# Layer 1's modulation moved from TensorE to VectorE in a two-layer trunk, with its second opening in another order

## The chip, the cores and the metric

The kernel runs on one core of a Trainium2 chip. The metric is the device time of one execution in microseconds (us). The core's engines run each its own queue in order: TensorE (PE, matrix multiplication), VectorE (DVE), ScalarE (ACT), GpSimd (POOL) and SyncE (SP, which here issues loads). They meet through semaphores.

## The reference

The trunk has two layers. In each, a condition c (one for the 512 latent tokens, c_ctx for the 256 context tokens) is turned into shift, scale and gate; the tokens are normalised, scaled and shifted, projected, and sent through four mixers whose outputs are merged by sigmoid gates.

```python
for l in range(DEPTH):                       # DEPTH = 2, D_MODEL = 1024
    mod_lat = (jax.nn.silu(c) @ w_ada[l] + b_ada[l])[:, None, :]
    mod_ctx = jax.nn.silu(c_ctx) @ w_ada[l] + b_ada[l]
    u_c, gate_c = adaln_modulate(h_ctx, mod_ctx)     # layer_norm(h) * (1 + scale) + shift, gate
    u_x, gate_x = adaln_modulate(h_lat, mod_lat)
    pc = split_proj(u_c @ w_in[l])
    px = split_proj(u_x @ w_in[l])
    ...                                              # gated DeltaNet, Hyena, GQA, differential attention
    out_x = merge_branches((ya_x, yb_x, yc_x, yd_x), px['merge'], w_br[l], w_out[l])
    new_lat = post_norm(h_lat, gate_x * out_x, ln_g[l], ln_b[l])
    if want_ctx:                                     # layer 0 only
        ...                                          # the same for the context tokens
    h_lat = new_lat

def merge_branches(ys, merge_logits, w_br, w_out):
    proj = jnp.einsum('blnw,nwd->blnd', jnp.stack(ys, axis=-2), w_br)
    g = jax.nn.sigmoid(merge_logits.reshape(*merge_logits.shape[:-1], N_BRANCH, D_MODEL))
    return jnp.sum(g * proj, axis=-2) @ w_out
```

## The kernel before

All arithmetic is float32. A weight product is three matmuls (`mm3`, L1012 to L1014) of a high and a low half of each operand. Weights come in pieces of 128x1024 (512 KB) through one stream: SyncE loads a piece into the ring `raw` of three, ScalarE makes its high half `whi` (L1775), POOL the low half `wlo` (L973), TensorE uses both. `pieces_used` in ScalarE's code is where the next split stands in its queue.

A layer runs these stages: the opening, the projection and scan of the gated DeltaNet (GDN), merge 0, Hyena, merge 1, grouped attention, merge 2, differential attention, merge 3, output projection. In layer 0 a tile has 768 tokens (latent and context), in layer 1 mostly 512.

A **merge** multiplies each of four feature blocks j of a mixer's output with a Silu of its projected gate, y_j, and then takes the branch matmuls. TensorE makes five projections (`project`), of which j=0 to 3 feed the Silus and the fifth a sigmoid. ScalarE does a split and Silu j for each (`t_sil`), then seven sigmoids of the gate logits (`t_sg`). VectorE makes `t_yv`, its high half `t_b_hi` and residue `t_b_lo`. TensorE then wants all four y's (`mg_y`) and does p = 0 to 3, two output blocks dd each; VectorE multiplies them by the sigmoids.

An **opening** is written out by hand, as a list of steps that all engines follow in that order (`opening(l)`). For layer 1 the steps are: `ada a, q`, one of four pieces of `w_ada` for group a (six groups of 512 outputs), two matmuls 2x512 with both conditions (L1152); `turn`, the transposes that put a group's row into `t_mod` by features; `sum`, `nrm` and `gain`, the end of layer 0's post norm of a token tile (evacuation, normalising by `t_wmv`, gain and bias, in part by POOL); `stat`, the layer's own statistics of a tile (`t_mv`) and its store to `h1`, on ScalarE's queue (L1927); `unit`, the normalising of that tile in place; `tap`, `blk` and `put`, the spectrum of Hyena's filter (`t_sd`, `t_sd_ctx`, `t_hstage`); and `u a`, one of eight feature blocks: six transposes on TensorE, scale and shift on ScalarE, high half and residue on VectorE. All six units stand ahead of the first u, and unit 0 waits for the six stores of `h1`, whose tiles it overwrites.

The output projection of layer 0 runs in two halves h; its list (`projecting(l)`) has `nrm` and `gain` of tiles 0 to 2 within the second half.

## Time and profile before

| | |
|---|---|
| three runs, median | 2758.19 us (2753.03 to 2763.46) |
| span of the profiled execution | 2761.2 us, first to last instruction |
| busy share of the span | PE 95%, PEld (weight loads) 82%, VectorE 56%, ScalarE 34%, POOL 20% |
| chain that ended last | PE 84%, VectorE 8%, ScalarE 3%, issue 2%, DMA 2% |
| mean granted TensorE clock | 0.985 of full speed |
| DMA | 251 MB, mean 91 GB/s |

The page gives no time of the profiled execution other than its span, which stands 0.1% above the median. In 40 equal slices of the span TensorE is busy for nine tenths or more in 35; the first has seven, and the 2nd, the 24th (1588 to 1657 us), the 26th and the 40th have eight. The second opening lies at 1559 to 1656 us. In the merges that the change touches the first Silu starts at 820.87 and 1089.39 (layer 0, n=1 and 2) and at 2194.71 and 2400.61 (layer 1). In the rows below a timeline row reads: start, duration, engine, line, operation, written tile <- read tiles, shapes, count, and in brackets the idle time of that engine just before and what ended it.

### The profile page before, as it was taken

What the parts mean: (1) busy time and instruction counts of PE and PEld (TensorE: products, weight loads), DVE (VectorE), ACT (ScalarE), POOL (GpSimd) and SP (SyncE); (2) the same over time, 40 slices, a digit from 0 to 9 for tenths busy, and PEclk for the clock granted to TensorE, in tenths of its full rate; (3) what the DMA queues carried; (4) which work ended last, traced back from release to release, by engine and by line L of the source; (5) the groups of instructions that cost most, each with busy time, mean ns of one, the idle gap of its engine ahead of it and who ended that gap; (6) DMA issues with size and microseconds to landing.
All of it is one profiled execution on the core that took longest, in us unless ns stands there. A gap on an engine that the chain in (4) does not pass through costs nothing.

```text
span 2761.2 us, 50245 instructions
## 1 busy us (share of the span) xinstructions
PE 2632.7 (95%) x21342; PEld 2268.3 (82%) x21342; DVE 1542.8 (56%) x2752; ACT 947.1 (34%) x1498; POOL 560.8 (20%) x232
## 2 busy tenths in 40 slices
PE   7899999999999999999999989899999999999998
PEld 1399888899999999997897538888778788888776
DVE  5755777427654443434647764668738643352656
ACT  0335333322322343224532233443343334433541
POOL 0122000120113211321023502200131132242032
PEclk9999999999999999999999999999999999999999
DMA  7421000332222112220134552100153331332033
GB/s 251 160 75 48 16 30 24 110 117 97 81 89 90 61 54 102 79 91 33 34 120 150 192 197 78 47 26 26 42 181 109 113 106 53 109 115 69 24 122 115
DMA packets 95165, 250.97 MB, mean 91 GB/s; under 512 B 11010, under 2 KB 32516, under 8 KB 94432
## 3 DMA queue, kind: packets, MB, share of 16 engines
q1 hardware_dynamic: 84170, 219.56, 23.9%
q10 hardware_dynamic: 10774, 28.19, 2.9%
q8 instruction: 171, 2.80, 0.4%
q14 instruction: 50, 0.41, 0.0%
HBM read 205.12 MB, written 35.26 MB: 87 GB/s over the span
## 4 chain that ended last, share of the span: by engine, by line
PE 84%; DVE 8%; ACT 3%; issue 2%; DMA 2%; SPq 0%; ACTq 0%; DVEq 0%
PE ps L1012 19%; PE ps L1014 19%; PE ps L1013 19%; PE ps L1020 6%; PE ps L1029 3%; PE ps L1041 2%; PE ps L1638 2%; PE ps L1152 2%; PE ps L1669 2%; PE ps L1652 2%; PE ps L1666 2%; PE ps L1198 1%; DVE t_gcv L2366 1%; PE ps L1106 1%; DMA t_raw<-in_w_ada 1%
## 5 line engine op out<-in xcount | busy, mean ns | idle before, releaser
L973 POOL TENSOR_TENSOR t_wlo<-t_raw,t_whi 128x1024 fp32r<-128x1024 f32 x217 | 534.1, 2462 | 2125.9 <-ACT t_whi L1775 2125.8
L1012 PE MATMUL ps<-t_u_hi,t_whi 128*128 128x384 f32 (+1 forms) x2368 | 845.5, 357 | 17.6 <-ACT t_oT L1846 6.7
L1014 PE MATMUL ps<-t_u_hi,t_wlo 128*128 128x384 f32 (+1 forms) x2368 | 825.9, 349 | 0.0
L1013 PE MATMUL ps<-t_u_lo,t_whi 128*128 128x384 f32 (+1 forms) x2368 | 825.1, 348 | 0.0
L1775 ACT ACTIVATE t_whi<-t_raw 128x1024 fp32r<-128x1024 f32 x235 | 248.3, 1057 | 773.9 <-PE ps L1014 704.7
L1012 PEld LDWEIGHTS ps<-t_u_hi,t_whi 128*128 128x128 f32 x2368 | 445.8, 188 | 52.7 <-issue 19.5
L1014 PEld LDWEIGHTS ps<-t_u_hi,t_wlo 128*128 128x128 f32 x2368 | 445.3, 188 | 23.7
L1013 PEld LDWEIGHTS ps<-t_u_lo,t_whi 128*128 128x128 f32 x2368 | 446.3, 188 | 21.0 <-issue 0.5
L1846 ACT ACTIVATE t_grp<-ps 128x256 f32<-128x256 f32 (+2 forms) x192 | 80.6, 435 | 232.5 <-PE ps L1029 134.5
L1012 PE MATMUL ps<-t_b_hi,t_whi 128*128 128x384 f32 (+1 forms) x384 | 137.7, 358 | 6.3 <-DVE t_acc L2358 3.4
L2366 DVE SCALAR_TENSOR_TENSOR t_gcv<-ps,t_par,t_gcv 128x128 f32<-128x128 f32 (+8 forms) x192 | 84.8, 494 | 98.0 <-ACT t_gcv L1846 96.2
L1014 PE MATMUL ps<-t_b_hi,t_wlo 128*128 128x384 f32 (+1 forms) x384 | 136.7, 356 | 0.0
L1013 PE MATMUL ps<-t_b_lo,t_whi 128*128 128x384 f32 (+1 forms) x384 | 136.3, 355 | 0.0
L2358 DVE TENSOR_TENSOR t_yv<-t_oT,t_sil 128x768 f32<-128x768 f32 (+1 forms) x28 | 58.6, 2092 | 133.1 <-ACT t_sil L1846 133.0
L3048 DVE TENSOR_REDUCE t_amx<-ps 128x1 f32<-128x768 f32 (+1 forms) x80 | 64.3, 843 | 98.6 <-PE ps L1638 98.1
L2366 DVE SCALAR_TENSOR_TENSOR t_hcv<-ps,t_par,t_hcv 128x384 f32<-128x384 f32 (+3 forms) x96 | 48.3, 546 | 115.2 <-ACT t_hcv L1846 114.2
L1152 PE MATMUL ps<-t_raw,t_cs 128*2 128x512 f32 x192 | 93.5, 624 | 7.6 <-DMA t_raw<-in_w_ada 7.6
L1846 ACT ACTIVATE t_prob<-ps,t_amx 128x768 f32<-128x768 f32 (+1 forms) x80 | 64.6, 812 | 90.4 <-DVE t_amx L3048 88.5
L2700 DVE COPY_PREDICATED t_grp<-t_masks,ps 128x256 f32<-128x256 uint8 x120 | 53.3, 444 | 66.7 <-PE ps L1029 61.1
L2358 DVE TENSOR_TENSOR t_yv<-ps,t_sg 128x768 f32<-128x768 f32 (+1 forms) x48 | 39.5, 824 | 89.9 <-PE ps L1014 89.8
L1012 PEld LDWEIGHTS ps<-t_b_hi,t_whi 128*128 128x128 f32 x384 | 72.6, 189 | 13.7 <-DVE t_acc L2358 4.5
L1846 ACT ACTIVATE t_pT<-ps 128x768 f32<-128x768 f32 (+2 forms) x108 | 78.9, 731 | 2.0 <-PE ps L1652 1.9
(322 smaller groups left out, 3926.7 us busy)
## 6 DMA issues: line engine op xcount, KB each, us to landing
t_raw<-in_w_in SPq DMA_DIRECT2D x184, 512.0 KB, 3.6
t_raw<-in_w_ada SPq DMA_DIRECT2D x48, 512.0 KB, 4.5
t_raw<-in_w_br SPq DMA_DIRECT2D x32, 512.0 KB, 3.8
t_raw<-in_w_out SPq DMA_DIRECT2D x24, 512.0 KB, 3.8
t_sg<-gate_logits SPq DMA_DIRECT2D x28, 384.0 KB, 4.3
hs<-t_hstage ACTq DMA_DIRECT2D x20, 512.0 KB, 4.5
t_hring<-hs SPq DMA_DIRECT2D x20, 512.0 KB, 6.1
t_prob<-t_pT ACTq DMA_DIRECT2D x56, 128.0 KB, 2.1
```

Of the source, the lines that this page charges most:

```text
L973: pool.tensor_tensor(lo, raw[:, s % RAW, :], hi.bitcast(f32), ALU.subtract)\
L1012: pe.matmul(o, lh, rh, start=first, stop=False)
L1013: pe.matmul(o, lh, rl, start=False, stop=False)
L1014: return pe.matmul(o, ll, rh, start=False, stop=last)
L1020: last = pe.matmul(ps[:, bank, c], lhs(h, c), rhs(h, c), start=True, stop=True)
L1029: last = pe.matmul(ps[r, bank, c], lhs[r, a], rhs[r, c], start=True, stop=True)
L1152: last = pe.matmul(ps[0:2, 6 + a % 2, :], cs[:, k, :], r[:, kk * 512:(kk + 1) * 512], start=k == 0, stop=k == KT - 1)
L1775: act.activation(conv_slot(c)[0], raw[:, s % RAW, :], ACT.Copy).then_inc(sems["w_hi"], 1)
L1846: return act.activation(o, i, f, **kw)
L2358: return dve.tensor_tensor(o, a, b, op)
L2366: return dve.scalar_tensor_tensor(out=o, in0=a, scalar=s, in1=b, op0=op0, op1=op1)
L3048: ln.done(dve.reduce_max(bias, slot(i % 2)[:, 0:nk], AX.X, negate=True), "at_max")
```

## The change

Layer 0's modulation stays as it is. Layer 1's leaves the opening and TensorE's `ada` and `turn` steps. Merges 1 and 2 of layer 0 now make layer 1's groups 0, 1 and 2, 3, and merges 1 and 2 of layer 1 make groups 4 and 5 (the gate). VectorE multiplies a 128x512 piece of `w_ada` (`t_ad_w`, 256 KB) by the condition's column and adds it to `t_ad_sum`, once for each of eight k and of two conditions (one for groups 4 and 5); TensorE sums over the 128 partitions with a column of ones; VectorE writes the result to `t_mod` or `t_grow`. ScalarE issues the loads of `t_ad_w` into a ring of three. The opening of layer 1 is reordered; statistics 0 to 2, units 0 to 2 and the first half of sums 3 to 5 move into the output projection of layer 0, and every unit waits for the stores of `h1` issued so far. In both layers ScalarE writes a u twice, as float32 and as its high half, and VectorE makes the residue alone. One of the spectrum's three blocks uses other PSUM banks in layer 1. SyncE issues three pieces of layer 1's `w_in` ahead of the opening's other loads. Some semaphores of the GDN stage are merged.

```diff
@@ opening(l), layer 1: a new list, without ada and turn
+    yield "part", 3, 1
+    yield "part", 4, 1
     yield "nrm", 3, 0
+    yield "part", 5, 1
+    yield "nrm", 4, 0
+    yield "gain", 3, 0
+    yield "tap", 0, 0
...
+    yield "stat", 5, 0
+    yield "unit", 4, 0
     yield "blk", 0, 0
     yield "tap", 1, 0
+    yield "unit", 5, 0
...
     yield "put", 0, 0
+    yield "u", 0, 0
...
+def conditioned(l, n):
+    if l == DEPTH - 1:
+        return ((l, 3 + n),) if 0 < n < 3 else ()
+    if l + 1 < DEPTH and 0 < n < 3:
+        return ((l + 1, 2 * n - 2), (l + 1, 2 * n - 1))
+    return ()
@@ projecting(l)
+                if h and at in (4, 5):
+                    for i in ((3, 4), (5,))[at - 4]:
+                        yield "part", i, 0
+                if h and at >= 5:
+                    yield "stat", at - 5, 0
+                if h and at >= 6:
+                    yield "unit", at - 6, 0
+                if h and at == 7:
+                    yield "unit", 2, 0
             yield "evac", h, n
+AD_RING, BIAS_AT = 3, 32
@@ TensorE
+            def condition_sum(group):
+                l, a = group
+                bank = 2 * (nslot[0] % 2)
+                ln.take("ad_used", KT)
+                claim(bank)
+                if a < 4:
+                    for j in range(4):
+                        for r in range(2):
+                            last = pe.matmul(ps[:, bank, 2 * j + r:2 * j + r + 1], ad_sum[:, r, j * P:(j + 1) * P],
+                                             ones[:, 0:1], start=True, stop=True)
+                else:
...
             def merge(l, n):
...
                 project(full, "mg_sg")
+                if waiting:
+                    condition_sum(waiting.pop(0))
                 ln.take("mg_y", BT)
                 for p in range(4):
+                    if p == 3 and waiting:
+                        condition_sum(waiting.pop(0))
@@ ScalarE
+            def store_tokens(i):
+                ln.take("wo_out")
+                act.dma_start(A["h1"][P * i:P * i + P, :], acc_t[:, i, :]).then_inc(sems["st_h"], 16)
+                tokens_stored[0] += 1
...
                     if kind == "unit":
-                        if l and a == 0:
-                            act.wait_ge(sems["st_h"], 16 * NT)
+                        if l:
+                            act.wait_ge(sems["st_h"], 16 * tokens_stored[0])
                         normed(a, rstd, 1, "ln_x")
...
+                        for dst in (uf[:, a % 2, :], u_hi[:, a, :]):
+                            for r, (c, d) in enumerate(segs(True)):
+                                last = run(dst[:, c:d], slot(u_slot(l, a))[:, c:d], ACT.Identity,
+                                           scale=mod[:, 8 + a, r:r + 1], bias=mod[:, a, r:r + 1])
                         ln.done(last, "ln_u")
...
+            def condition_loads(parts, n):
+                for _ in range(min(n, len(parts))):
+                    (l, a), k = parts.pop(0)
+                    x = taken[0]
+                    if x >= AD_RING:
+                        act.wait_ge(sems["ad_used"], x - AD_RING + 1)
+                    act.dma_start(ad_w[:, x % AD_RING, :], A["w_ada"][l, a, k // 2][:, k % 2 * 512:k % 2 * 512 + 512])\
+                        .then_inc(ad_ld[x % AD_RING], 16)
+                    taken[0] += 1
             def merge(l, n):
...
+                condition_loads(parts, AD_RING)
                 for j in range(ahead, BT):
+                    if j:
+                        condition_loads(parts, 2)
                     pieces_used()
...
                     ln.done(run(sg[:, d, 0:w], sg[:, d, 0:w], ACT.Sigmoid), "mg_sg")
+                    if d == 3:
+                        condition_loads(parts, 2)
                 pieces_used()
...
-                pieces_used(4)
+                for p in range(4):
+                    condition_loads(parts, products_before(l, n, p))
+                    pieces_used()
@@ VectorE
                     if kind == "u":
                         ln.take("ln_u")
-                        split(uf[:, a % 2, :], u_hi[:, a, :], u_lo[:, a, :], "ln_split")
+                        ln.done(tt(u_lo[:, a, :], uf[:, a % 2, :], u_hi[:, a, :].bitcast(f32), ALU.subtract), "ln_split")
...
+            def condition_product(group, k, place):
...
+                dve.wait_ge(ad_ld[x % AD_RING], 16 * (x // AD_RING + 1))
+                for r in conditions(group):
+                    part, c = ad_sum[:, r, :], cs[:, k, r:r + 1]
+                    if k == 0:
+                        ins = ts(part, ad_w[:, x % AD_RING, :], c, None, ALU.mult)
+                    else:
+                        ins = stt(part, ad_w[:, x % AD_RING, :], c, part, ALU.mult, ALU.add)
...
                     ln.step(tt(b_lo[:, j, 0:w], yv[:, 0:w], b_hi[:, j, 0:w].bitcast(f32), ALU.subtract), "mg_y")
+                    products(2)
...
                 for p in range(4):
+                    if p in (0, 3):
+                        summed_up()
+                    products(products_before(l, n, p))
```

`products_before` is 3, 3, 2, 0 for p = 0 to 3 in layer 0's merges and nothing in layer 1's; `summed_up` is VectorE's step behind a condition sum. On ScalarE, in merge 1 of layer 0, before (`t_whi` is a weight split, `t_sil` a Silu, in brackets the semaphores that a row waits for):

```order
L1775 ACTIVATE t_whi<-t_raw 128x1024 [waits stream_used,raw_ld2,fence_dve,fence_pe]
L1846 ACT_TABLE_LOAD
L1846 ACTIVATE t_sil<-ps 128x768
L1775 ACTIVATE t_whi<-t_raw 128x1024 [waits raw_ld0,stream_used]
L1846 ACTIVATE t_sil<-ps 128x768
L1775 ACTIVATE t_whi<-t_raw 128x1024 [waits raw_ld1,stream_used]
L1846 ACTIVATE t_sil<-ps 128x768 [waits mg_y]
```

and after, where `ad_used` counts VectorE's products:

```order
L2166 DMA t_ad_w<-in_w_ada 128x512 [waits gl_st0,gl_st1,fence_dve,fence_pe]
L2166 DMA t_ad_w<-in_w_ada 128x512 x2
L1829 ACTIVATE t_whi<-t_raw 128x1024 [waits raw_ld2,stream_used]
L1900 ACT_TABLE_LOAD
L1900 ACTIVATE t_sil<-ps 128x768
L2166 DMA t_ad_w<-in_w_ada 128x512 [waits ad_used] x2
L1829 ACTIVATE t_whi<-t_raw 128x1024 [waits raw_ld0,stream_used]
L1900 ACTIVATE t_sil<-ps 128x768
L2166 DMA t_ad_w<-in_w_ada 128x512 [waits ad_used] x2
L1829 ACTIVATE t_whi<-t_raw 128x1024 [waits raw_ld1,stream_used]
L1900 ACTIVATE t_sil<-ps 128x768 [waits mg_y]
```

Three loads now stand ahead of the first split, and two that wait for VectorE ahead of each later one. On VectorE in the same merge, before (y_0 and y_1):

```order
L2358 TENSOR_TENSOR t_yv<-t_oT,t_sil 128x768 [waits mg_sil,fence_act,fence_pe]
L2842 CAST t_b_hi<-t_yv 128x768 [waits dve_step]
L2358 TENSOR_TENSOR t_b_lo<-t_yv,t_b_hi 128x768 [waits dve_step]
L2358 TENSOR_TENSOR t_yv<-t_oT,t_sil 128x768 [waits mg_sil,mg_y]
L2842 CAST t_b_hi<-t_yv 128x768 [waits dve_step]
L2358 TENSOR_TENSOR t_b_lo<-t_yv,t_b_hi 128x768 [waits dve_step]
```

and after:

```order
L2451 TENSOR_TENSOR t_yv<-t_oT,t_sil 128x768 [waits mg_sil,fence_act,fence_pe]
L2991 CAST t_b_hi<-t_yv 128x768 [waits dve_step]
L2451 TENSOR_TENSOR t_b_lo<-t_yv,t_b_hi 128x768 [waits dve_step]
L2455 TENSOR_SCALAR t_ad_sum<-t_ad_w,t_cs 128x512 [waits ad_ld0,mg_y]
L2455 TENSOR_SCALAR t_ad_sum<-t_ad_w,t_cs 128x512
L2459 SCALAR_TENSOR_TENSOR t_ad_sum<-t_ad_w,t_cs,t_ad_sum 128x512 [waits ad_ld1,ad_used]
L2459 SCALAR_TENSOR_TENSOR t_ad_sum<-t_ad_w,t_cs,t_ad_sum 128x512
L2451 TENSOR_TENSOR t_yv<-t_oT,t_sil 128x768 [waits mg_sil,ad_used]
L2991 CAST t_b_hi<-t_yv 128x768 [waits dve_step]
L2451 TENSOR_TENSOR t_b_lo<-t_yv,t_b_hi 128x768 [waits dve_step]
```

Four instructions of the products stand between y_0 and y_1. On ScalarE at the end of layer 0's output projection, before (`t_wrs` and `t_rstd` are deviations, `t_acc<-...t_wrs` a post norm, `t_acc<-...t_rstd` a unit; the units come later, behind all six stores):

```order
L1775 ACTIVATE t_whi<-t_raw 128x1024 [waits raw_ld2,stream_used]
L1846 ACTIVATE t_acc<-t_acc,t_nmr,t_wrs 128x1024 [waits ln_n]
L1775 ACTIVATE t_whi<-t_raw 128x1024 [waits raw_ld0,stream_used]
L1846 ACTIVATE t_wrs<-t_wmv,t_cst 128x1 [waits stream_used,ln_var]
L1846 ACTIVATE t_wrs<-t_wmv,t_cst 128x1 [waits ln_var]
L1846 ACTIVATE t_acc<-t_acc,t_nmr,t_wrs 128x1024 [waits ln_n]
```

and after:

```order
L1927 DMA h1<-t_acc 128x1024 [waits wo_out]
L1900 ACTIVATE t_rstd<-t_mv,t_cst 128x1 [waits ln_var]
L1829 ACTIVATE t_whi<-t_raw 128x1024 [waits raw_ld2,stream_used]
L1927 DMA h1<-t_acc 128x1024 [waits wo_out]
L1900 ACTIVATE t_rstd<-t_mv,t_cst 128x1 [waits ln_var]
L1900 ACTIVATE t_acc<-t_acc,t_nmr,t_rstd 128x1024 [waits ln_n,st_h]
L1829 ACTIVATE t_whi<-t_raw 128x1024 [waits raw_ld0,stream_used]
L1927 DMA h1<-t_acc 128x1024 [waits wo_out]
L1900 ACTIVATE t_rstd<-t_mv,t_cst 128x1 [waits ln_var]
L1900 ACTIVATE t_acc<-t_acc,t_nmr,t_rstd 128x1024 [waits ln_n,st_h] x2
L1900 ACTIVATE t_wrs<-t_wmv,t_cst 128x1 [waits ln_var] x2
```

Three stores and three units, which wait for the stores' landing (`st_h`), now stand ahead of the post norm of tiles 3 to 5, and one weight split stands behind the first of them.

## Rows read from the trace of the kernel before

**Rows 1.** The page, part 1: busy time, share of the span, instructions.
```profile
PE 2632.7 (95%) x21342; PEld 2268.3 (82%) x21342; DVE 1542.8 (56%) x2752; ACT 947.1 (34%) x1498; POOL 560.8 (20%) x232
```

**Rows 2.** Second opening: L1152 alone, all engines (PE, PEld, DVE, ACT, POOL, PEclk, DMA, GB/s), timeline.
```profile
1559.00:1656.00 97.00, 44.10 (x96) 6.65 (x96) 0.98 0.61 212
...
1556.00:1615.00 59.00, 53.77 (x149) 16.53 (x149) 45.85 (x69) 7.75 (x15) 9.12 (x4) 1.00 0.65 226
...
1559.29 1.88 DVE L2358 TENSOR_TENSOR t_acc<-ps,t_gb 128x512 f32<-128x512 f32 x3 [10.52 <-PE ps L1014]
...
1628.70 1.23 ACT L1846 ACTIVATE t_oT<-ps,t_mod 128x512 f32<-128x512 f32 x2 [0.85 <-issue]
...
1655.65 0.76 PE L1012 MATMUL ps<-t_u_hi,t_whi 128*128 128x512 f32 x1 [2.03 <-ACT t_oT L1846]
```

**Rows 3.** Timeline of merge 1 of layer 0: ScalarE, VectorE, POOL.
```profile
818.50 1.06 ACT L1775 ACTIVATE t_whi<-t_raw 128x1024 fp32r<-128x1024 f32 x1 [10.94 <-DMA t_raw<-in_w_in]
...
839.51 1.06 ACT L1775 ACTIVATE t_whi<-t_raw 128x1024 fp32r<-128x1024 f32 x1 [6.56 <-PE ps L1014]
...
840.48 0.79 ACT L1846 ACTIVATE t_sil<-ps 128x768 f32<-128x768 f32 x1
...
847.84 1.06 ACT L1775 ACTIVATE t_whi<-t_raw 128x1024 fp32r<-128x1024 f32 x1
...
821.82 1.03 DVE L2358 TENSOR_TENSOR t_yv<-t_oT,t_sil 128x768 f32<-128x768 f32 x1 [10.59 <-ACT t_sil L1846]
...
833.06 2.48 DVE L2358 TENSOR_TENSOR t_yv<-t_oT,t_sil 128x768 f32<-128x768 f32 x1 [3.96 <-ACT t_sil L1846]
...
836.16 0.96 DVE L2358 TENSOR_TENSOR t_b_lo<-t_yv,t_b_hi 128x768 fp32r<-128x768 f32 x1
...
832.33 2.39 POOL L973 TENSOR_TENSOR t_wlo<-t_raw,t_whi 128x1024 fp32r<-128x1024 f32 x1 [5.65 <-ACT t_whi L1775]
```

**Rows 4.** Timeline of the other merges that change: layer 0 n=2, layer 1 n=1, n=2.
```profile
1090.34 1.03 DVE L2358 TENSOR_TENSOR t_yv<-t_oT,t_sil 128x768 f32<-128x768 f32 x1 [11.98 <-ACT t_sil L1846]
...
1120.16 1.06 ACT L1775 ACTIVATE t_whi<-t_raw 128x1024 fp32r<-128x1024 f32 x1
...
2195.44 0.97 DVE L2358 TENSOR_TENSOR t_yv<-t_oT,t_sil 128x512 f32<-128x512 f32 x1 [7.44 <-ACT t_sil L1846]
...
2202.80 2.43 DVE L2358 TENSOR_TENSOR t_yv<-t_oT,t_sil 128x512 f32<-128x512 f32 x1 [1.20 <-ACT t_sil L1846]
...
2211.92 0.50 PE L1012 MATMUL ps<-t_b_hi,t_whi 128*128 128x512 f32 x1
...
2401.34 0.98 DVE L2358 TENSOR_TENSOR t_yv<-t_oT,t_sil 128x512 f32<-128x512 f32 x1 [8.93 <-ACT t_sil L1846]
...
2414.42 1.06 ACT L1775 ACTIVATE t_whi<-t_raw 128x1024 fp32r<-128x1024 f32 x1 [3.89 <-PE ps L1014]
...
2419.75 0.50 PE L1012 MATMUL ps<-t_b_hi,t_whi 128*128 128x512 f32 x1
```

**Rows 5.** Groups of instructions by form: busy us, mean ns of one, idle before.
```profile
L2366 DVE SCALAR_TENSOR_TENSOR t_net<-t_net 128x512 f32<-128x512 f32 x3 | 2.1, 692 | 0.1
...
L1243 PE MATMUL ps<-t_cst,t_gsq 128*128 128x1 f32 x80 | 9.4, 242 | 0.0
```

**Rows 6.** Timeline near the end of layer 0: POOL, ScalarE's queue; landing of L1927's six stores.
```profile
1550.97 7.08 POOL L979 TENSOR_TENSOR t_acc<-t_acc,t_lng 128x1024 f32<-128x1024 f32 x3
...
1576.41 0.33 ACTq L1927 DMA_DIRECT2D h<-t_acc  x1
...
DMA to landing us min/median/max: 4.1/6.0/7.2
```

**Rows 7.** Timeline and window of TensorE behind a wait, layer 1's first merge.
```profile
2017.69 0.80 PE L1012 MATMUL ps<-t_b_hi,t_whi 128*128 128x512 f32 x1 [2.94 <-DVE t_b_lo L2358]
...
2017.60:2020.40 2.80, 2.71 (x6) 2.15 (x7) 0.03 (x1) 2.80 (x5) 0.38 (x1) 0.50 0.34 135
```

**Rows 8.** Timeline of ScalarE in the first opening.
```profile
127.50 2.36 ACT L1846 ACTIVATE t_oT<-ps,t_mod 128x512 f32<-128x512 f32 x4 [7.72 <-PE ps L1106]
```

248 lines of the change are left out of this document (151 added, 97 removed).

## The prediction

> **What bounds the kernel now.** I read the page first. TensorE is busy for 95% of the span [rows 1], so over most of it time goes only where TensorE's instruction count or its waits go. That is an average, so I then read the two kinds of stage that the change touches, each by its own rows.
>
> The second opening is the stretch from the last evacuation of layer 0's output projection to layer 1's first projection matmul, 1559.3 to 1655.65, about 96 us [rows 2]. TensorE spends 44.1 us of it on the 96 modulation matmuls [rows 2], but it isn't the only full engine: in the first 59 us VectorE is busy for 45.85 [rows 2]. After that the eight u's (transposes, scale and shift on ScalarE, split on VectorE) run from 1628.70 in a ping-pong of three engines [rows 2].
>
> A merge (n=1 of layer 0) reads best on ScalarE and VectorE. TensorE runs five projections at 8.32 us each, as the splits at 839.51 and 847.84 show [rows 3]; its branch matmuls start right behind, at about 847.7. ScalarE and VectorE keep up with ease: y_2, a product of 2.48 us, its cast and its residue, takes 4.06 from 833.06 to 836.16 + 0.96 and is done 2.4 us before the next split [rows 3]. So in a merge TensorE bounds, and the other two have some slack; what is put into them is free only up to that.
>
> **The change, part by part. The four merges.** In merges 1 and 2 of both layers VectorE makes two products after each y_j. One product of a k is 128x512 per condition. The nearest row is the multiply-add on 128x512 at 692 ns [rows 5]. Layer 0's merges make groups for two conditions, so two products are four instructions, 2.6 us back to back (0.65 each, a little of the 0.69 being overlap); layer 1's have one condition, two instructions, 1.43.
>
> What matters is where ScalarE now waits. The ring for the loads holds three pieces. Before the split and the Silu of j=1, 2 and 3 ScalarE issues two loads, and each waits for the product that frees its buffer: the products after y_(j-1). So the weight split and Silu j stand in the queue behind VectorE's products of j-1, and y_j stands behind Silu j. A loop closes that did not exist: the second load's issue 0.4 (a store's issue is 0.33 [rows 6]), split 0.96 (to the Silu's start), Silu 0.8, y 4.06 [rows 3], products 2.6 and gaps 0.2, together 9.0 us against TensorE's 8.32. In layer 1, on 512 columns instead of 768, it is 0.4 + 0.97 + 0.6 + 3.6 (2.43 [rows 4] with cast and residue) + 1.43 + 0.2 = 7.2 against 5.4 (2419.75 - 2414.42 [rows 4]). And TensorE takes the condition sum, which wants all eight products, ahead of the branch matmuls.
>
> So the branch matmuls start at y_0's start, plus y_0, its products, three loops, and (layer 0) the bias row of 1x1024, which I put at 1.25 (two 692 ns instructions less an overlap [rows 5]):
> - layer 0, n=1: 821.82 + 2.62 + 2.6 + 27.0 + 1.25 = 855.3 against 847.8 [rows 3]: 7.5 us of wait.
> - layer 0, n=2: 1090.34 + the same 33.5 = 1123.8 against 1120.1 [rows 4]: 3.7.
> - layer 1, n=1: 2195.44 + 2.2 + 1.43 + 21.6 = 2220.7 against 2212.0 [rows 4]: 8.7.
> - layer 1, n=2: 2401.34 + 2.16 + 1.43 + 21.6 = 2426.5 against 2419.8 [rows 4]: 6.7.
>
> Sum 26.6. The low end, about 18, has the products at 0.5 us each; the high end, about 33, has layer 0's first loads in the way. On the latter: the split of the merge's first piece waits for its load until 818.50, after 10.94 us of idle [rows 3], so that landing is on the path. Three loads of 256 KB are now issued at the same time on ScalarE's queue; 768 KB at the 226 GB/s of [rows 2] are 3.5 us, so each n=1 merge may start 0 to 3.5 us later. I take 0, since the raw load is the earlier one, and 2 each in the case that it goes wrong. The Trainium skill (DMA: Bandwidth & Descriptors, "Issuing engines are not separate DMA queues") says that transfers issued by ScalarE and by SyncE run on the same DMA engines and interleave, so that another issuer saves the issuing alone. By that rule the sum would be some 4 us higher, an estimate; no row shows the two side by side.
>
> **TensorE's clock behind a wait.** After a wait of 2.94 us in layer 1's first merge the granted clock is 0.50, the lower level of 1.2 GHz, from 2017.6 to 2020.4, and six matmuls take 2.80 us [rows 7], 0.45 each where a projection of 24 in 5.4 us has 0.23. That costs about 1.4 us, with the change of level 1.5. Four new waits of more than 3 us cost 4 x 1.5 = 6; ends 3 (two of them fall short) and 8.
>
> **TensorE's sums.** Four groups take eight one-column matmuls each: 80 such take 9.4 us [rows 5], so 0.95 for eight, 3.8 for four. The two gate groups are one 2x512 matmul each, 44.1/96 = 0.46 [rows 2]. Together 4.7, on TensorE's path. The second group of a merge is summed before p=3; its products lie beside two dd steps of 4.16 us each and cost nothing as long as VectorE keeps up.
>
> **The second opening.** TensorE's 44.1 us go. What is late next is VectorE, and ahead of it ScalarE. Three things set the new length.
> - Unit 0 is now in the output projection, and ScalarE waits for all stores issued so far before it, then has a weight split and the third token tile's deviation behind it, which VectorE waits for before its last evacuation. POOL's three additions run from 1550.97 to 1558.05 [rows 6], so the second ends at 1555.7 and store 1 is issued at about 1556.5. Its landing took 4.1 to 7.2 us, median 6.0, for the six stores of before [rows 6], beside the big modulation loads that are gone now. With a landing of L the last evacuation starts at 1559.7 + L: 1562.7 with L=3, 1563.8 with 4.1.
> - VectorE's work from there to the first u. It was 45.85 busy us from 1556 to 1615 [rows 2]; three token tiles' statistics (1.5 each), three half sums with theirs (1.25 each) and four modulation rows (0.68 each) go or move ahead, 11 in all by their durations in that stretch; 35 stay. With L=3 the first u can start at 1597.6. Two more store waits (units 3 and 4 each wait for the store just issued) hide beside this work only in part.
> - The eight u's. They took 1628.70 to 1655.65, 27 us [rows 2]. Each now has four activations instead of two: the second pair costs 1.23 [rows 2], 9.8 for eight, while VectorE's cast goes. I take 35.
>
> That ends at 1632.2 with L=3, a gain of 23.4. The same schedule laid out by hand with L=5.4 ends at 1641.6, a gain of 14, so about 3.9 us per us of landing. With L=4.1, the shortest landing seen, it is 19; low clock on an idle TensorE takes 1: I take **18**, with ends 10 (L=6.0 and the clock) and 25 (L=2.6).
>
> **The first opening.** Layer 0's u's take the second pair of activations too: 2.36 for four [rows 8], so 1.18 a u, 9.4 for eight, of which ScalarE's idle 7.72 ahead of them [rows 8] can take most. I put 2, ends 0 and 3.
>
> **The sum.** 26.6 + 6 + 4.7 + 2 - 18 = +21.3. The page gives a span of 2761.2, 0.1% above the median of 2758.19; I add to the median: 2779.5, so **2780 us**. The ends one by one: the waits alone give -9 and +6, the clock -3 and +2, the opening -7 and +8; together (root of squares, they are independent) about 13 each way, 2767 to 2793.
>
> **The rivals.**
> A, not slower: VectorE's y is long only because POOL's residue of the weight split (2.39 at 832.33) lies on it: 2.48 instead of 1.03 [rows 3]. If the shifted order takes y off POOL's time, a loop of layer 0 is 7.5, under the 8.32, and one of layer 1 is 5.5. Layer 0's waits vanish, layer 1's shrink to 5 in all, the clock to 3: 5 + 3 + 4.7 + 2 - 18 = -3, 2755; with L=2.6 it is 2748. It decides when y takes less than 3.3 us on layer 0. For it: the product is 1.03 in y_0, where no residue overlaps. Against it: POOL's residue always starts when a split ends, and in the new order the split still stands just before Silu and y.
> B, the landings go wrong: L=6.0 in the opening (gain 10) and the raw loads of two merges pushed by 2 us each: 26.6 + 4 + 6 + 4.7 + 2 - 10 = +33, 2791.
> C, TensorE was the bound of the opening after all and the whole 44.1 comes back, the merges as forecast: 26.6 + 6 + 4.7 + 2 - 44.1 = -5, 2753. For it: TensorE has 53.77 of 59 us there [rows 2]. Against it: VectorE has 45.85 of the same 59, and loses no more than 11 of it.
> D, C with A's merges: 5 + 3 + 4.7 + 2 - 44.1 = -29, 2729. The Trainium skill (Perfetto Trace Analysis, "Identifying the Most-Contended Engine") judges TensorE by its weight loads, 82% of the span here against VectorE's 56% [rows 1], and has the most contended engine relieved first; by that rule D is what comes. The rows of the merges speak against it: the work lands on a loop, not in idle time.
>
> **How the numbers follow.** A difference of 0.5%, 13.8 us, is about what a measurement of this kernel can tell from no change: faster is below 2744.4, slower above 2772. Chances: forecast 0.58 (2767 to 2793), A 0.20, B 0.10, C 0.08, D 0.04. Faster: D and a quarter of A, with a good opening: 0.09. Same: the rest of A, C, and the lower tenth of the forecast: 0.29. Slower: 0.62. The range leaves out D, the low tail of A and the top of B: **2747 to 2797**.
>
> **What would show it.** Right: in the trace after, in merge 1 of layer 0 the split of j=2 and j=3 ends ScalarE's idle time on VectorE's t_ad_sum, the period of y_j is near 9 us, and TensorE shows a wait of 7 us ahead of the one-column matmuls, with a granted clock of 0.5 behind it; the opening is near 78 us, with ScalarE waiting for the h stores. Wrong: y at 1.0 us with no POOL overlap (A); an opening under 60 us (C); first projection pieces landing late (B). What would make all of it wrong is loads that land after the products want them, since then VectorE waits for DMA inside the loop.

## The result, and the profile after

| | before | after |
|---|---|---|
| median, us | 2758.62 (2753.03 to 2763.46, 4 runs) | 2810.97 (2808.15 to 2816.34, 4 runs) |
| ratio, 95% interval | | 1.019 (1.0165 to 1.0214) |
| span of the profiled execution, us | 2761.2 | 2806.3 |
| mean granted TensorE clock | 0.985 | 0.972 |

The change makes the kernel slower by 52 us. The forecast had slower, 2780, by 21 us; its range ended at 2797. The page of the kernel after, part 1 (busy time, share of the span, instructions), with one line of its part 6 (loads, KB each, us to landing):

```profile
PE 2618.1 (93%) x21298; PEld 2280.3 (81%) x21298; DVE 1610.8 (57%) x2821; ACT 965.2 (34%) x1530; POOL 561.6 (20%) x232
...
t_ad_w<-in_w_ada ACTq DMA_DIRECT2D x48, 256.0 KB, 3.0
```

TensorE's 44.1 us of modulation are gone [rows 2], yet it is busy only 15 us less than before [rows 1]: the sums came in, and other work ran at a lower clock. VectorE has 68 us more. The loads themselves land in 3.0 us at the median, and no row of VectorE in this trace waits for one.

**Merge 1 of layer 0.** Timeline of the kernel after (start us, us, engine, line, operation, tiles, and in brackets the idle time before it and what ended it), VectorE first, then ScalarE:

```profile
819.92 1.03 DVE L2451 TENSOR_TENSOR t_yv<-t_oT,t_sil 128x768 f32<-128x768 f32 x1 [11.51 <-ACT t_sil L1900]
...
827.24 2.49 DVE L2451 TENSOR_TENSOR t_yv<-t_oT,t_sil 128x768 f32<-128x768 f32 x1 [2.33 <-ACT t_sil L1900]
...
831.36 2.87 DVE L2459 SCALAR_TENSOR_TENSOR t_ad_sum<-t_ad_w,t_cs,t_ad_sum 128x512 f32<-128x512 f32 x4
836.55 2.48 DVE L2451 TENSOR_TENSOR t_yv<-t_oT,t_sil 128x768 f32<-128x768 f32 x1 [2.33 <-ACT t_sil L1900]
...
845.85 2.44 DVE L2451 TENSOR_TENSOR t_yv<-t_oT,t_sil 128x768 f32<-128x768 f32 x1 [2.33 <-ACT t_sil L1900]
...
852.88 1.22 DVE L2451 TENSOR_TENSOR t_ad_sum<-t_ad_sum,t_grow 1x1024 f32<-1x1024 f32 x1
```
```profile
816.60 1.06 ACT L1829 ACTIVATE t_whi<-t_raw 128x1024 fp32r<-128x1024 f32 x1 [11.86 <-DMA t_raw<-in_w_in]
...
825.38 1.06 ACT L1829 ACTIVATE t_whi<-t_raw 128x1024 fp32r<-128x1024 f32 x1 [5.59 <-DVE t_ad_sum L2459]
...
834.69 1.06 ACT L1829 ACTIVATE t_whi<-t_raw 128x1024 fp32r<-128x1024 f32 x1 [7.55 <-DVE t_ad_sum L2459]
...
843.99 1.06 ACT L1829 ACTIVATE t_whi<-t_raw 128x1024 fp32r<-128x1024 f32 x1 [7.54 <-DVE t_ad_sum L2459]
```

Before, the split's idle time ended on TensorE and two splits stood 8.33 us apart [rows 3]. Now VectorE's products end it and the splits stand 9.31 apart: the loop that the forecast closed, with 9.0: its products take 2.87 where the forecast had 2.6. VectorE waits for a Silu, ScalarE for a product, TensorE for both. The product of y is 2.49 us, as POOL's residue (826.51, 2.41 long) still lies on it.

TensorE in the same merge, the condition sum and what stands behind it; then a window around it (us, busy time of PE, PEld, DVE, ACT, POOL, and behind them the granted clock), and the second wait of the merge:

```profile
854.15 3.58 PE L1502 MATMUL ps<-t_cst,t_ad_sum 128*128 128x1 f32 x16 [9.04 <-DVE t_ad_sum L2451]
...
858.37 0.52 PE L1042 MATMUL ps<-t_b_hi,t_wlo 128*128 128x384 f32 x1
858.69 0.52 PE L1040 MATMUL ps<-t_b_hi,t_whi 128*128 128x384 f32 x1
...
863.89 0.33 PE L1040 MATMUL ps<-t_b_hi,t_whi 128*128 128x384 f32 x1
864.06 0.34 PE L1041 MATMUL ps<-t_b_lo,t_whi 128*128 128x384 f32 x1
```
```profile
854.00:858.00 4.00, 3.85 (x17) 3.85 (x18) 0.26 (x2) 3.49 (x5) 0.16 (x1) 0.50 0.18 66
858.00:862.00 4.00, 4.00 (x14) 4.00 (x14) 3.94 (x4) 0.46 (x1) 2.21 (x1) 0.50 0.16 46
```
```profile
879.30 0.42 PE L1040 MATMUL ps<-t_b_hi,t_whi 128*128 128x384 f32 x1 [2.24 <-DVE t_acc L2451]
...
889.26 1.84 PE L1502 MATMUL ps<-t_cst,t_ad_sum 128*128 128x1 f32 x16
```

TensorE sits idle for 9.04 us. Behind it the granted clock is 0.50, the lower level of 1.2 GHz: the sum takes 3.58 us instead of the 1.84 of the second one, and some seventeen matmuls follow at a distance of 0.32 us (858.37 to 858.69) instead of 0.17 (863.89 to 864.06). At 879.30 there is a wait that the forecast did not have: the second group's products delay VectorE's sums of the branch outputs.

The first sums of the other three merges (layer 0 n=2, layer 1 n=1 and n=2) in the timeline of TensorE, kernel after:

```profile
1143.43 3.58 PE L1502 MATMUL ps<-t_cst,t_ad_sum 128*128 128x1 f32 x16 [4.81 <-DVE t_ad_sum L2451]
...
2248.78 1.86 PE L1507 MATMUL ps<-t_ad_sum,t_cst 128*2 128x512 f32 x2 [6.00 <-DVE t_ad_sum L2459]
...
2465.47 1.87 PE L1507 MATMUL ps<-t_ad_sum,t_cst 128*2 128x512 f32 x2 [6.01 <-DVE t_ad_sum L2459]
```

In layer 1's n=1 merge something comes before that. ScalarE's first split there, kernel before and then after, and a wait of TensorE's projections after:

```profile
2192.33 1.06 ACT L1775 ACTIVATE t_whi<-t_raw 128x1024 fp32r<-128x1024 f32 x1 [6.80 <-DMA t_raw<-in_w_in]
...
2221.11 1.06 ACT L1829 ACTIVATE t_whi<-t_raw 128x1024 fp32r<-128x1024 f32 x1 [8.66 <-DMA t_raw<-in_w_in]
...
2224.18 0.47 PE L1040 MATMUL ps<-t_u_hi,t_whi 128*128 128x512 f32 x1 [1.97 <-ACT t_sil L1900]
```

SyncE issues this piece at 2188.54 before and at 2215.46 after, so the split starts 3.8 us behind the issue before and 5.7 after. Ahead of it ScalarE has only issued the first three modulation loads.

**The second opening.** From the end of layer 0's output projection to layer 1's first projection matmul it was 96.4 us (1559.25 to 1655.65 [rows 2]) and is 86.5 (1592.24 to 1678.77), 9.9 shorter. Kernel after, VectorE around the last evacuation, ScalarE ahead of it, then POOL:

```profile
1583.13 2.88 DVE L2459 SCALAR_TENSOR_TENSOR t_acc<-t_oT,t_acc 128x512 f32<-128x512 f32 x1
...
1599.43 1.88 DVE L2451 TENSOR_TENSOR t_acc<-ps,t_gb 128x512 f32<-128x512 f32 x3
1601.43 0.69 DVE L2459 SCALAR_TENSOR_TENSOR t_acc<-t_oT,t_acc 128x512 f32<-128x512 f32 x1
```
```profile
1593.95 0.29 ACT L1900 ACTIVATE t_rstd<-t_mv,t_cst 128x1 f32<-128x1 f32 x1 [9.01 <-DVE t_mv L2472]
1594.05 0.33 ACTq L1927 DMA_DIRECT2D h<-t_acc  x1
...
1596.69 1.24 ACT L1900 ACTIVATE t_acc<-t_acc,t_nmr,t_rstd 128x1024 f32<-128x1024 f32 x1 [1.05 <-DMA h<-t_acc]
```
```profile
1585.43 8.43 POOL L1007 TENSOR_TENSOR t_acc<-t_acc,t_lng 128x1024 f32<-128x1024 f32 x3
```

The last evacuation starts 7.2 us after TensorE's end, where the forecast had 4.5 with the landing of 4.1 that it took (1563.8 for 1559.3). It is less the stores that ScalarE waits for (1.05 us and once more 0.36) than VectorE (9.01), so that store 1 is issued at 1594.05, 1.8 us behind TensorE's end, where the forecast had it 2.8 ahead. The half sums that were moved ahead fall into POOL's time and take 2.88, 2.04 and 2.04 us instead of the 0.69 of the one at 1601.43, and POOL's three additions take 8.43 instead of 7.08 [rows 6]. The first three stores land in this time (least, median, most):

```profile
DMA to landing us min/median/max: 2.6/2.6/2.6
```

The answer of [rows 6] was 4.1/6.0/7.2. Behind the last evacuation TensorE has little to do, and in the middle of the opening its clock is at the lower level. Windows of the kernel after:

```profile
1610.00:1620.00 10.00, 3.36 (x8) 0.57 (x4) 9.83 (x13) 1.53 (x2) 5.48 (x4) 0.50 0.19 77
1620.00:1630.00 10.00, 7.42 (x13) 2.97 (x13) 5.11 (x12) 4.49 (x7) 6.46 (x3) 0.61 0.20 81
...
1592.20:1678.80 86.60, 47.83 (x130) 21.90 (x129) 56.82 (x86) 36.55 (x56) 15.63 (x7) 0.74 0.22 85
```

VectorE fills the ten microseconds from 1610 (9.83): it is the bound there, and TensorE, which has 3.36, runs at 0.50. From the last evacuation to the first u (1640.15) 40.7 us pass, of which VectorE is busy for 33.2. Its one long wait in them is for TensorE, for eight matmuls of the spectrum:

```profile
1628.94 2.36 DVE L2459 SCALAR_TENSOR_TENSOR t_sd_ctx<-ps,t_sd_ctx 128x1024 f32<-128x1024 f32 x2 [4.75 <-PE ps L1226]
```

**Where the 52 us lie.** Take in both traces the stretch from the first of the projections that lead into a merge to the end of its last branch matmul (us):

| merge | before | after | longer |
|---|---|---|---|
| layer 0, n=1 | 788.77 to 881.08 | 785.95 to 899.53 | 21.3 |
| layer 0, n=2 | 1078.28 to 1153.40 | 1096.76 to 1186.07 | 14.2 |
| layer 1, n=1 | 2172.70 to 2234.17 | 2199.62 to 2273.68 | 12.6 |
| layer 1, n=2 | 2392.34 to 2442.01 | 2431.66 to 2491.57 | 10.2 |

Together 58.3. The second opening gives 9.9 back, and the first projection of layer 0, behind the first opening, ends 1.5 later. The rest, some us either way, lies in stages that the change hardly touches, and sums to -4.8. That makes 45.1, the difference of the two spans. The medians differ by 52: the span of before (2761.2) lies above its median time and that of after (2806.3) below its own. The merges were forecast at 37.3 and the two openings at -16. So both parts of the sum were wrong by size, and in the same direction.

### The profile page after: what moved, and what is told of

Same layout as the page of the kernel before. It is cut to its first block, busy times and chain, and to the rows that moved or that the text cites. A ratio compares the mean times of both kernels' runs of the same rounds, so it can differ in the third digit from the quotient of the medians.

```text
span 2806.3 us, 50349 instructions
## 1 busy us (share of the span) xinstructions
PE 2618.1 (93%) x21298; PEld 2280.3 (81%) x21298; DVE 1610.8 (57%) x2821; ACT 965.2 (34%) x1530; POOL 561.6 (20%) x232
## 4 chain that ended last, share of the span: by engine, by line
PE 75%; DVE 14%; ACT 5%; issue 3%; DMA 2%; ACTq 1%; SPq 0%; DVEq 0%
PE ps L1040 17%; PE ps L1042 16%; PE ps L1041 16%; PE ps L1048 6%; PE ps L1057 3%; PE ps L1069 2%; PE ps L1692 2%; PE ps L1723 2%; DVE t_yv L2451 2%; PE ps L1706 2%; PE ps L1720 2%; ACT t_whi L1829 1%; PE ps L1134 1%; DVE t_gcv L2459 1%; PE ps L1226 1%
## 5 line engine op out<-in xcount | busy, mean ns | idle before, releaser
L1041 PEld LDWEIGHTS ps<-t_b_lo,t_whi 128*128 128x128 f32 x384 | 75.2, 196 | 5.4
L1042 PEld LDWEIGHTS ps<-t_b_hi,t_wlo 128*128 128x128 f32 x384 | 74.8, 195 | 5.9
```

The costliest lines, as they stand in the source:

```text
L1041: pe.matmul(o, lh, rl, start=False, stop=False)
L1042: return pe.matmul(o, ll, rh, start=False, stop=last)
```

## The experiments

Each edit is a difference to the kernel after. Kernels of one batch share their runs of the kernel before (medians 2758.78, 2757.73, 2752.87 and 2757.77 in the order of the batches); all ratios are to that.

### What the modulation costs where it now stands

No group is computed by VectorE, and no load of it is issued, nor of its bias rows; the order of the opening stays. The kernel leaves the modulation of layer 1 out: that layer runs with layer 0's shift, scale and gate.

```diff
 def conditioned(l, n):
+    return ()
...
```

> Leaves out layer 1's modulation altogether: no loads, products, sums or bias rows in the merges, so that layer 1 runs with layer 0's shift, scale and gate. All else is the changed kernel. Theory 1 (the ledger of the two traces: the four merges lost 21.7 + 13.3 + 12.4 + 8 = 55 us, the second opening gained 10): about 2756, so slightly under before, and the merges stand as in before. Theory 2 (part of the loss lies outside the merges, in the reordered opening or in the changed stages around it): 2765 or more.

Measured: 2751.83, ratio 0.9977 (0.9966 to 0.9988), the first theory's side and 4 us below its number. In its trace the four stretches of the table above are as long as before, within 0.2 us in all. So the merges' part costs 2810.97 - 2751.83 = 59 us, and everything else that the change does gives 7 back. Even a modulation at no cost at all would leave the new opening with 0.2% to show.

### The loads behind the Silu

ScalarE issues the two loads after split and Silu, so neither stands behind the wait for the products. The loads that stood behind the fourth sigmoid move behind the last one.

```diff
-                    if j:
-                        condition_loads(parts, 2)
                     pieces_used()
...
                     ln.done(run(folded(sil[:, j % 2, 0:w], l == 0), s, ACT.Silu), "mg_sil")
+                    if j:
+                        condition_loads(parts, 2)
...
```

> The changed kernel with ScalarE's loads behind Silu j instead of ahead of its split, and the fourth sigmoid's loads behind the eighth. Nothing else moves. Theory 1 (the loop through ScalarE's queue sets the pace): in merge 1 of layer 0 the y's go back to a period of 8.3 from 9.3, TensorE's wait ahead of the sum falls from 9.0 to about 2.5, in the other merges to 1.4 to 2.2, and with the clock that is 18 to 28 us in all: 2783 to 2793. Theory 2 (VectorE beside POOL sets the pace whatever the queue's order): waits as they are, within 5 us of 2811.

Measured: 2790.11, 1.0116 (1.009 to 1.0143), 21 us less than after: the first theory's number. Merge 1 of layer 0, VectorE, in this kernel:

```profile
827.12 0.96 DVE L2450 TENSOR_TENSOR t_yv<-t_oT,t_sil 128x768 f32<-128x768 f32 x1
...
829.70 5.01 DVE L2458 SCALAR_TENSOR_TENSOR t_ad_sum<-t_ad_w,t_cs,t_ad_sum 128x512 f32<-128x512 f32 x4
834.74 0.96 DVE L2450 TENSOR_TENSOR t_yv<-t_oT,t_sil 128x768 f32<-128x768 f32 x1
```

y_j no longer waits for ScalarE; the period is 7.6 us, which VectorE fills without a gap, and the waits ahead of the sums are 3.8, 1.9, 2.3 and 2.2 us. And the product of y takes 0.96: it has left POOL's time, as rival A had it, but by an edit and not in the kernel that was forecast. The four products took its place beside POOL and are 5.01 instead of 2.87. What POOL costs VectorE moved from one instruction to the next and got no less.

### The sums later

The first group's sum stands ahead of p=1, the second's behind p=3, and the second group's products move one p later with it.

```diff
-                if waiting:
-                    condition_sum(waiting.pop(0))
                 ln.take("mg_y", BT)
                 for p in range(4):
-                    if p == 3 and waiting:
+                    if p == 1 and waiting:
                         condition_sum(waiting.pop(0))
...
+                if waiting:
+                    condition_sum(waiting.pop(0))
...
```

> The changed kernel with TensorE's first condition sum of a merge ahead of p=1 instead of ahead of p=0, and the second behind the last p; the products of the second group move one p later with it. The loads stay ahead of the splits. Theory 1 (the loop stays, only the last products and the bias row leave TensorE's path): the waits ahead of the branch matmuls fall by the products and the bias, 4.1 us each in layer 0 and 1.5 in layer 1, 11 in all, with some clock 11 to 18: 2793 to 2800. Theory 2 (the sum's wait is the whole loss): 25.9 us of waits go and the clock with them, 2775 or less.

Measured: 2798.94, 1.0141 (1.0116 to 1.0166), 12 less than after, the first theory. TensorE now waits for y itself (3.9, 0.4, 4.5 and 4.4 us for t_b_lo): the loop is as long as in the kernel after, and TensorE no longer waits for the products behind the last y.

### Both together

> Both edits: the loads behind the Silus and the sums one p later. Theory 1 (loop and sum together are the loss): all waits ahead of the branch matmuls go, 25.9 us, the clock stays high, about 10 to 14 more: 2770 to 2776, with the sums' own matmuls, 9 to 10 us at full clock, left over the 2756 of the kernel without modulation. Theory 2 (VectorE's added work delays the branch outputs as well): a wait of 2 us or more stays in each of layer 0's merges among p = 1 to 3, and 2780 or more.

Measured: 2780.47, 1.0081 (1.006 to 1.0102), 30.5 less than after. That is 4.5 above the first theory's range and at the edge of the second's. With every sum at the full clock, this trace gives their price (groups: line, count, busy us, mean ns):

```profile
L1502 PE MATMUL ps<-t_cst,t_ad_sum 128*128 128x1 f32 x64 | 7.4, 245 | 0.0
L1507 PE MATMUL ps<-t_ad_sum,t_cst 128*2 128x512 f32 x4 | 2.0, 592 | 0.0
```

9.4 us, twice the forecast's 4.7. The waits that are left are VectorE's delays in the p steps and behind them: 2.1 twice for t_acc, 2.9 and 0.6 for t_mod, 2.0 and 0.7 for t_b_lo. So the waits ahead of the sums were most of it, as the first theory says, and the delays of the second are there as well.

### Work for TensorE in the waits

Matmuls of constants fill the four waits ahead of the sums: 8, 4, 5 and 5.

```diff
                 if waiting:
+                    bank = 2 * (nslot[0] % 2)
+                    claim(bank)
+                    for _ in range({(0, 1): 8, (0, 2): 4}.get((l, n), 5)):
+                        pe.matmul(ps[:, bank, :], cst[:, C_ID, :],
+                                  cst[:, C_LE:C_LE + 4, :].rearrange("p a b -> p (a b)"), start=True, stop=True)
                     condition_sum(waiting.pop(0))
```

> The changed kernel with 8, 4, 5 and 5 matmuls 128x512 of constants on TensorE in the four waits ahead of the merges' first condition sum, into the sum's own bank, which the sum then overwrites. Theory 1 (the low clock behind the waits costs time of its own: in the first merge the sum took 3.4 us instead of 1.8, and 17 matmuls behind it 0.32 instead of 0.17): 4 us in each of layer 0's merges and 2 in layer 1's, 9 to 13 in all, 2798 to 2802, with waits as long as they were. Theory 2 (the clock's loss is absorbed by what waits later in the merge): within 3 us of 2811.

Measured: 2798.73, 1.0137 (1.0109 to 1.0165), 12.2 less than after, with nothing of the dependences changed. TensorE in merge 1 of layer 0, and windows over the wait and behind the sum:

```profile
854.27 1.95 PE L1502 MATMUL ps<-t_cst,t_ad_sum 128*128 128x1 f32 x16 [1.22 <-DVE t_ad_sum L2456]
...
850.00:854.00 4.00, 3.06 (x8) 1.03 (x6) 3.83 (x5) 0.23 (x1) 0.00 (x0) 1.00 0.25 94
857.00:860.00 3.00, 3.00 (x12) 3.00 (x11) 2.96 (x4) 1.58 (x2) 2.03 (x1) 0.50 0.27 93
```

The sum starts where it did (854.15) and takes 1.95 us instead of 3.58, as the clock was 1.00 in the wait. But it doesn't stay there: behind the first few matmuls at the full clock some ten are 0.32 apart once more, and it is the same behind the sum of layer 0's n=2. A sum and the 25 matmuls behind it took 10.43, 9.26, 8.49 and 9.37 us in the kernel after and takes 7.78, 7.79, 6.79 and 6.79 here. With every instruction at the full clock it is 6.12 in layer 0, as the second sums there show, and 6.79 in layer 1. So the low clock behind the waits cost 4.3, 3.1, 1.7 and 2.6 us in the kernel after, 12 in all, where the forecast had 6, and the constants took 8 of it away. By the traces the four merges are 8.1 shorter too; where the rest of the 12.2 lies isn't shown.

### The opening: four edits

The high half of a u by VectorE's cast again, in place of the second activations:

```diff
-                        for dst in (uf[:, a % 2, :], u_hi[:, a, :]):
+                        for dst in (uf[:, a % 2, :],):
...
-                    ln.done(tt(u_lo[:, a, :], uf[:, a % 2, :], u_hi[:, a, :].bitcast(f32), ALU.subtract), "ln_split")
+                    split(uf[:, a % 2, :], u_hi[:, a, :], u_lo[:, a, :], "ln_split")
```

> The changed kernel with u's high half by VectorE's cast again, so two activations a u instead of four, in both openings. Theory 1 (the last five u's stand on ScalarE, 1.23 us each too many, less VectorE's cast of 0.56): 3 to 6 us in the second opening and 1 to 2 in the first, 2803 to 2807. Theory 2 (the second pair hides): within 2 us of 2811.

Measured: 2809.95, 1.018 (1.0157 to 1.0203), 1 us less than after. The second theory, by the median: the added activations lie beside other work. In this kernel's trace the opening is 82.9 us, 3.6 shorter; why the median shows none of it stays open. In the old order of the steps the same edit counts, as the sum of all edits shows below.

The moved halves, statistics and units behind the last evacuation again, in the same order (the `yield`s leave the loop of `projecting` for its end):

```diff
-                if h and at in (4, 5):
-                    for i in ((3, 4), (5,))[at - 4]:
-                        yield "part", i, 0
-                if h and at >= 5:
-                    yield "stat", at - 5, 0
...
             yield "evac", h, n
+    for i in range(3, NT):
+        yield "part", i, 0
+    for i in range(3):
+        yield "stat", i, 0
+    for i in range(3):
+        yield "unit", i, 0
```

> The changed kernel with the steps that were moved into the output projection (half sums 3 to 5, statistics and units 0 to 2) put behind its last evacuation instead of ahead of it. Theory 1 (VectorE is full from there on, so the work costs as much behind as ahead): the last evacuation comes on time, 7 us earlier, and the first u starts when it did: 2808 to 2815. Theory 2 (beside POOL's additions the half sums take 2.0 to 2.9 us instead of 0.7, which ends when they run apart): 2802 to 2806.

Measured: 2819.01, 1.0217 (1.0195 to 1.0239), 8 us more than after, beyond either theory. The last evacuation then starts with TensorE's end, and still the kernel is slower: what the late evacuation costs is less than what the moved steps save.

Eighteen matmuls of constants between the spectrum's steps in the opening (7, 4, 3 and 4):

```diff
+                    if l and (kind, a, b) in (("tap", 0, 0), ("tap", 0, 2), ("tap", 0, 3), ("blk", 0, 0)):
+                        warm({("tap", 0): 7, ("tap", 2): 4, ("tap", 3): 3, ("blk", 0): 4}[kind, b])
...
```

> The changed kernel with 18 matmuls 128x512 of constants into a free PSUM bank where TensorE waits in the first third of the second opening; their result is used nowhere. Theory 1 (TensorE's low clock behind its waits is on the path: eight spectrum matmuls took 6.26 us instead of 3.70 and VectorE waited 4.75 for them): 3 to 5 us less, 2806 to 2808. Theory 2 (VectorE sets the pace and the clock costs nothing): within 2 us of 2811, or slower by what the added matmuls delay.

Measured: 2810.5, 1.0188 (1.0161 to 1.0214). The clock over the opening rises from 0.74 to 0.86, the opening of the trace falls from 86.5 to 84.2, and the time moves by 0.5, less than four runs can tell from nothing: the second theory. The opening's instructions on TensorE are longer at the low clock, but little waits for that: VectorE's wait for the spectrum falls from 4.75 to 3.85 us.

The opening in the order of before, with only the modulation's steps taken out, and nothing moved into the output projection:

```diff
 def opening(l):
...
-    yield "part", 3, 1
-    yield "part", 4, 1
...
+    for q in range(4):
...
```

> The changed kernel with the second opening in the order of the kernel before, without its modulation steps, and nothing of it in the output projection. Theory 1 (the new order is what made the opening shorter): the 10 us of the opening are lost, 2818 to 2824. Theory 2 (taking the modulation out made it shorter, the order is worth little): 2807 to 2815.

Measured: 2809.43, 1.0182 (1.016 to 1.0203), 1.5 less than after, the second theory. The whole new order, with the steps that were moved, is worth nothing that these runs can tell: taking TensorE's modulation out of the old order does the same. In the trace this opening is even shorter, 81.5 us (1596.22 to 1677.73) for 86.5; what takes that back in the time isn't shown. Two rows of ScalarE of this kernel, the first and the last u, and then the same of the kernel after:

```profile
1655.43 1.23 ACT L1897 ACTIVATE t_oT<-ps,t_mod 128x512 f32<-128x512 f32 x2
...
1675.18 1.32 ACT L1897 ACTIVATE t_oT<-ps,t_mod 128x512 f32<-128x512 f32 x2
```
```profile
1640.15 1.24 ACT L1900 ACTIVATE t_oT<-ps,t_mod 128x512 f32<-128x512 f32 x2 [3.93 <-PE ps L1134]
...
1649.53 1.23 ACT L1900 ACTIVATE t_oT<-ps,t_mod 128x512 f32<-128x512 f32 x2 [7.02 <-PE ps L1134]
...
1676.32 1.23 ACT L1900 ACTIVATE t_oT<-ps,t_mod 128x512 f32<-128x512 f32 x2 [1.95 <-DVE t_hstage L2459]
```

Counted from the end of the output projection (1596.22 here, 1592.24 after) the new order starts its first u 11 us earlier, 47.9 for 59.2, and its last 5 us later, 84.1 for 79.0. The second u waits 7.02 us for the transposes on TensorE, which stand behind a spectrum block. So the early start did not shorten the phase: it ends when its later inputs come.

### Is there a version that beats both?

All edits that helped or did no harm: both merge edits, the u's by VectorE, the old order.

> The whole modulation of layer 1 in the merges, loads behind the Silus, sums one p later, the old order of the second opening without modulation steps, u's high half by VectorE; the second group's products in blocks as in the run with the loads and sums alone (2780). Theory 1 (edits add: 4 to 7 for the opening by the traces): 2773 to 2777. Theory 2 (the opening's gain is taken back by what is behind it, as the medians of its two single runs hinted): 2778 to 2782.

Measured: 2770.57 (10 runs), 1.0041 (1.0028 to 1.0055). That is 10 less than the two merge edits alone, and below the first theory's range: the old order and VectorE's cast together are worth more than the 1 and 1.5 that they showed alone. The traces place most of it: the opening takes 77.8 us (1579.61 to 1657.42) where the kernel with both merge edits has 85.5, while the four merges are alike. From the first u to the projection it is 18.1 us, and 22.3 in the old order with the second pair of activations. So there, with little else between the u's, ScalarE's second pair costs 4.2 by these two traces.

The same with the second group's products spread over the dd steps:

```diff
-                    products(products_before(l, n, p))
...
+                        if len(conditioned(l, n)) > 1:
+                            products(((0, 0), (1, 1), (2, 1), (2, 1))[p][dd])
...
```

> The whole modulation of layer 1 in the merges, with all that helped: loads behind the Silus, sums one p later, the second group's products spread over the steps of p = 1 to 3, the second opening in the old order without modulation steps, u's high half by VectorE. Theory 1 (each edit keeps its gain): 2780 less 2 for the order, 3 for the high half, 5 to 8 for the waits on t_acc and t_mod: 2767 to 2771, still over before. Theory 2 (products beside POOL push the branch outputs out wherever they stand): 2773 to 2779.

Measured: 2781.83, 1.01 (1.0086 to 1.0114), 0.6% more than without by the ratios, and outside both theories. In its place stands a new wait of 5.1 us ahead of the second sum in both merges of layer 0, here in the first:

```profile
889.03 3.58 PE L1499 MATMUL ps<-t_cst,t_ad_sum 128*128 128x1 f32 x16 [5.12 <-DVE t_ad_sum L2447]
```

Only the two gate groups in layer 1's merges, one condition each; groups 0 to 3 on TensorE in the opening, in the order of before; loads, sums and u's as above:

```diff
     if l == DEPTH - 1:
         return ((l, 3 + n),) if 0 < n < 3 else ()
-    if l + 1 < DEPTH and 0 < n < 3:
-        return ((l + 1, 2 * n - 2), (l + 1, 2 * n - 1))
     return ()
...
```

> A mixture: groups 0 to 3 of layer 1 stay on TensorE in the second opening, in the order of the kernel before, and only the two gate groups go to VectorE in layer 1's merges, with the loads behind the Silus and the sum ahead of p=1; u's high half by VectorE. Theory 1 (the opening loses the 32 matmuls of two groups, 15 us, of which VectorE's work leaves 10 to 13, and the two merges pay 2 to 4 us each): 2750 to 2754, under the kernel before. Theory 2 (the opening stands on VectorE and its u's whatever TensorE does): 2756 to 2764.

Measured: 2762.13, 1.003 (1.0018 to 1.0043), in the second theory's range. Even the third of the groups that is cheapest to move costs a little more than it gives. No version that computes the modulation beats the kernel before.

## Why the prediction was right in sign and too small

The direction came out right because the largest term, the loop, did. The other terms failed: the clock behind a wait and TensorE's sums were put at half their size, the second group's products were put at nothing, and the opening was to end a fixed time behind its first u. The amounts:

| term | forecast | measured | from |
|---|---|---|---|
| waits ahead of the first sums | 26.6 | 25.9 | 9.04 + 4.81 + 6.00 + 6.01 |
| clock behind them | 6 | 11.7 | the 25 matmuls behind each sum |
| sums at the full clock | 4.7 | 9.4 | trace of both merge edits |
| waits for branch outputs in layer 0 | 0 | 4.5 | 2.24 twice |
| not placed one by one | 0 | 7 | the remainder |
| the four merges | 37.3 | 59 | after less the kernel without modulation |
| both openings | -16 | -7 | that kernel less before; -8.4 in the trace of after |
| in all | 21.3 | 52 | |

**The loop was right.** Period 9.31 for 9.0, the bias row 1.22 for 1.25, waits of 25.9 for 26.6 in sum; by merge 9.0 for 7.5, 4.8 for 3.7, 6.0 for 8.7 and 6.0 for 6.7. Layer 1 was put too high and layer 0 too low, so the closeness of the sum is in part luck.

**The clock was mis-sized.** The term took one wait of 2.94 us with six slow matmuls [rows 7] as the price of each, 1.5. Behind 9.04 us the sum lost 1.7 us and the matmuls behind it 2.6, so 4.3 in one merge; behind 4.81, 6.00 and 6.01 it was 3.1, 1.7 and 2.6. So the price didn't follow the length of the wait alone, and the one row lay below all four.

**The sums were counted in the wrong unit.** [rows 5] lists 80 records in 9.4 us, which is 0.12 each and right. The code has eight calls for a sum; the trace has 16 records for it (x16, x64 in the four). The forecast priced calls with the row of a record. The same holds for the two gate sums: x4 for two calls. It could be seen before: the code behind [rows 5] makes 40 calls, and the 96 matmuls of [rows 2] are 48 (six groups, four pieces, two each).

**The second group did cost.** "Cost nothing as long as VectorE keeps up" failed at its condition: the branch sums came late by 2.24 us in each merge of layer 0, and the granted clock from 878 to 886 was 0.79. Spreading the products did not help, since the second sum then waited. Of the 7 us not placed, that clock is 1.6: the 48 matmuls from 879.30 to the second sum take 9.96 us, and 8.40 in layer 0's n=2. Another 3.9 is in the projections ahead of layer 1's first merge, 43.2 us instead of 39.3: the wait of 1.97 for the Silu, behind the late landing of the raw load, and a granted clock of 0.72 from 2224 to 2230 behind it. The rest stays open.

**The opening.** Four steps failed. First, the last evacuation was due 4.5 late by a store's landing of 4.1; the landing was shorter than any seen before (2.6), and it was 7.2 late, because VectorE's moved half sums waited for POOL. Second, VectorE's work from there to the first u was put at 35 and read as a path of its own; VectorE is busy for 33.2, but 40.7 pass, with 4.75 of them a wait for TensorE's spectrum matmuls, which the sum of busy times leaves out. Third, the u's took 38.6 instead of 35, though in the old order with the same activations they took 22.3 (from 1655.43 to 1677.73): in the new order their length is set by what they wait for. Fourth, the model that the first u plus a fixed length sets the end was wrong as such: the old order, whose first u is 11 us later after TensorE's end (59.2 for 47.9), gives the same time. That the low clock takes 1 was not contradicted: raising the clock gave 0.5, within the noise. (The prediction's own sum here, 1597.6 and 35, is 1632.6 and not 1632.2, which changes nothing.)

**The rivals.** A fell: y kept its 2.49, and where an edit did take it off POOL's time the products took the delay. B's landing in the opening did not come: 2.6. Of its pushed raw loads, 2 us in each n=1 merge, layer 1's came: the split there starts 5.7 us behind the issue of its load instead of 3.8, and TensorE waits 1.97 for the Silu that follows. It is so in every trace with loads in that merge (8.4 to 9.2 us of idle time ahead of that split) and in neither without them (6.80 before, 6.94 in the kernel without modulation). In layer 0 it isn't clear: 11.86 for 10.94, but 11.21 with the two gate groups alone, where that merge has no loads. The Trainium skill (DMA: Bandwidth & Descriptors, "Issuing engines are not separate DMA queues") would have transfers interleave; the landing in layer 1 fits that, and no run here shows that interleaving is the cause. C and D fell with the opening, which gave 9.9 of 44.1. The Trainium skill (Perfetto Trace Analysis, "Identifying the Most-Contended Engine") would relieve TensorE first; the kernel that relieved it of a third of the groups' work, in the cheapest way tried, was not faster (1.003), and the measurement decides. Even without any modulation, all 44.1 us of it gone from TensorE, the kernel was 0.2% faster and no more.
